# Looking up a top-k's keys with compare-and-multiply operations, and sharing a table's remainders between GpSimd and VectorE

## The edit

The lookup of before works on one block of 128 tokens and one side at a time: an equality of each place against 0 to 15 (128x2048), a multiplication by the key numbers (128x2048) and a reduction. After, the places of both blocks and both sides are made at once, and for each rank r of 16 one operation on 128x512 compares the places with r and multiplies by the r-th key number, into a plane of `keyed`; four reductions then sum over the planes.

For the first 48 tiles, VectorE makes the remainder of the second half of every odd tile (24 halves a layer) at fixed places within its own instruction order, and GpSimd makes the six other halves of every four tiles. VectorE's pass over tiles 40 to 47 behind the top-k is gone. SyncE's and TensorE's waits follow the new division.

```diff
+POOL_QUAD, DVE_QUAD = 6, 2
+EARLY_QUADS = GATE0 // 4
+SHARED_KEYS = ({(0, 4): 0, (1, 10): 1, (2, 12): 2, (3, 15): 3, (4, 14): 4}, {(1, 1): 5, (2, 4): 6, (3, 8): 7, (4, 7): 8})
+SHARED_PAIRS = ({(0, 0): 9, (1, 4): 10, (3, 0): 11, (4, 4): 12}, {(0, 4): 13, (2, 1): 14, (3, 5): 15})
+SHARED_PICKS, SHARED_SUMS, SHARED_LAST = {0: 16, 5: 17, 12: 18}, 19, 23
...
+        def early_lo(i, s, h):
+
+            if s % 2 and h:
+                return lo_dve, i * DVE_QUAD + 2 * (U0 - Q0) + (s + 1) // 2
+            return lo_pool, i * POOL_QUAD + 2 * Q0 + (1, 2, 3, 0, 4, 5, 6)[2 * s + h]
...
-                def u_lower(i):
+                def u_lower(i, early=False):
                     for s in range(4):
-                        for h in range(2):
+                        for h in range(1 if early and s % 2 else 2):
...
-                with pool.Fori(0, EARLY // 4) as i:
-                    u_lower(i)
+                with pool.Fori(0, EARLY_QUADS) as i:
+                    u_lower(i, early=True)
...
+                def shared_half(n):
+
+                    u_lower_half(n // 2, 1 + 2 * (n % 2), 1)
...
-                    for step in steps:
+                    for n, step in enumerate(steps):
                         for r in range(rows):
+                            if (n, r) in shared:
+                                shared_half(shared[n, r])
                             last = step(r)
                         settled(dve)
...
-                for b in range(TB):
-                    link(v.tensor_single_scalar(place_u[:, 0, :], pos[:, b, :], 4, op=ALU.logical_shift_right))
-                    link(v.tensor_single_scalar(place_u[:, 1, :], pos[:, b, :], 15, op=ALU.bitwise_and))
-                    link(v.tensor_copy(place_f, place_u))
-                    for s in range(2):
-                        link(v.tensor_tensor(
-                            eq, place_f[:, s, :].rearrange("p (n a) -> p n a", a=1).broadcast_to([P, PICKS, TOPK]),
-                            iota16.rearrange("p (a n) -> p a n", a=1).broadcast_to([P, PICKS, TOPK]), ALU.is_equal))
-                        side = i_topf[:, b, :, :].rearrange("p (h s) n -> p h s n", s=2)[:, :, s:s + 1, :]
-                        eq4 = eq.rearrange("p (h k) r -> p h k r", h=PH)
-                        link(v.tensor_tensor(eq4, eq4, side.broadcast_to([P, PH, TOPK, TOPK]), ALU.mult))
-                        link(v.tensor_reduce(chosen[:, s, b, :], eq, AX.X, ALU.add))
+                pos3 = posf.rearrange("p (m k) -> p m k", k=TOPK)
+                link(v.tensor_single_scalar(place_u[:, :, 0, :], pos3, 4, op=ALU.logical_shift_right))
+                link(v.tensor_single_scalar(place_u[:, :, 1, :], pos3, 15, op=ALU.bitwise_and))
+                link(v.tensor_copy(place_f, place_u.rearrange("p m s k -> p (m s) k")))
+                sides = i_topf.rearrange("p b k n -> p (b k) n")
+                for r in range(TOPK):
+                    if r in SHARED_PICKS:
+                        shared_half(SHARED_PICKS[r])
+                    last = v.scalar_tensor_tensor(
+                        keyed[:, r, :, :], place_f, float(r),
+                        sides[:, :, r:r + 1].broadcast_to([P, TB * HP, TOPK]), ALU.is_equal, ALU.mult)
+                link(last)
+                keyed_by_side = keyed.rearrange("p r (b h s) k -> p s b h k r", b=TB, s=2)
+                for n in range(4):
+                    shared_half(SHARED_SUMS + n)
+                    s, b = n // 2, n % 2
+                    last = v.tensor_reduce(chosen[:, s, b, :].rearrange("p (h k) -> p h k", k=TOPK),
+                                           keyed_by_side[:, s, b, :, :, :], AX.X, ALU.add)
+                link(last)
...
-                settled(dve)
-                with dve.Fori(EARLY // 4, GATE0 // 4) as i:
-                    u_lower(i)
+                for n in range(SHARED_LAST, 2 * EARLY_QUADS):
+                    shared_half(n)
```

More of the change, by code:

```diff
@@ L68 @@
 SUBKEYS = SPEC
-CAND, EQ, SCORES = 24576, 26624, 28672
+CAND, SCORES = 24576, 28672
+PLACE = 16128
 A0, B0, O0, Q0, U0, V0, TILES = 0, 8, 16, 24, 40, 168, 296
 OUT_ORDER = (6, 7, 4, 5, 0, 1, 2, 3)
-EARLY = 40
 GATE0, GROUPS = 48, 64
 GATE1 = GATE0 + GROUPS
-LO_POOL = 2 * (O0 + 8) + 2 * EARLY + 2 * GROUPS
+POOL_QUAD, DVE_QUAD = 6, 2
+EARLY_QUADS = GATE0 // 4
+LO_POOL = 2 * (O0 + 8) + POOL_QUAD * EARLY_QUADS + 2 * GROUPS
 LO_DVE = 2 * TILES - LO_POOL
@@ L82 @@
 FNET_SUMS, HYENA_SUMS, ATTN_SUMS = 2, 4, 2
-DVE_STEPS = 55
+DVE_STEPS = 42
+SHARED_KEYS = ({(0, 4): 0, (1, 10): 1, (2, 12): 2, (3, 15): 3, (4, 14): 4}, {(1, 1): 5, (2, 4): 6, (3, 8): 7, (4, 7): 8})
+SHARED_PAIRS = ({(0, 0): 9, (1, 4): 10, (3, 0): 11, (4, 4): 12}, {(0, 4): 13, (2, 1): 14, (3, 5): 15})
+SHARED_PICKS, SHARED_SUMS, SHARED_LAST = {0: 16, 5: 17, 12: 18}, 19, 23
 class Signal:
@@ L209, in hybrid_encoder @@
         cand = area(CAND, PH * TOPK * TOPK).rearrange("p (h a b) -> p h a b", h=PH, a=TOPK)
-        eq = area(EQ, PICKS * TOPK).rearrange("p (n r) -> p n r", r=TOPK)
         v_top = onef[:, 0:512].rearrange("p (b k n) -> p b k n", b=TB, k=HP)
@@ L216, in hybrid_encoder @@
         minus_j = chosenf[:, 0:SEQ]
-        place_u = onef[:, 0:256].bitcast(U32).rearrange("p (s n) -> p s n", s=2)
-        place_f = onef[:, 256:512].rearrange("p (s n) -> p s n", s=2)
+        posf = onef[:, 1792:2048].bitcast(U32)
+        place_u = area(PLACE, 512).bitcast(U32).rearrange("p (m s k) -> p m s k", s=2, k=TOPK)
+        place_f = onef[:, 0:512].rearrange("p (m k) -> p m k", k=TOPK)
+        keyed = area(CAND, TOPK * 2 * TB * PICKS).rearrange("p (r m k) -> p r m k", r=TOPK, k=TOPK)
         const_in = sig("const_in", 0)
@@ L335, in lo_count @@
             return lo_dve, 2 * (n - Q0) + h + 1
[L337 to L341, removed]
+        LO_G = 2 * Q0 + POOL_QUAD * EARLY_QUADS - 2 * GATE0
+        LO_T = 2 * (U0 - Q0) + DVE_QUAD * EARLY_QUADS - 2 * GATE1
+        LO_V = LO_T + 2 * P
+        def early_lo(i, s, h):
+            if s % 2 and h:
+                return lo_dve, i * DVE_QUAD + 2 * (U0 - Q0) + (s + 1) // 2
+            return lo_pool, i * POOL_QUAD + 2 * Q0 + (1, 2, 3, 0, 4, 5, 6)[2 * s + h]
         def crossed(tensor_tensor, b):
@@ L417, in stream @@
                         sp.dma_start(raw[:, s, :], table[l, j, :, :]).then_inc(raw_in[s].sem, 16)
[L419 to L422, removed]
+                with sp.Fori(1, EARLY_QUADS + 1) as i:
+                    for s in range(4):
+                        for h in range(2):
+                            signal, count = early_lo(i - 1, s, h)
+                            sp.wait_ge(*at(signal, l, count))
+                        sp.dma_start(raw[:, s, :], tab_u[l, i * 4 + s, :, :]).then_inc(raw_in[s].sem, 16)
                 with sp.Fori(GATE0 // 4 + 1, GATE1 // 4 + 1) as i:
@@ L785, in _, with u_tile @@
                 pe.wait_ge(*at(scores_dve, l, 2))
-                def u_tile(i, s, signal, offset):
+                def u_tile(i, s, signal=None, offset=0):
                     j = i * 4 + s
@@ L790, in u_tile @@
                     for h in range(2):
-                        pe.wait_ge(*at(signal, l, j * 2 + offset + h + 1))
+                        source, count = (signal, j * 2 + offset + h + 1) if signal else early_lo(i, s, h)
+                        pe.wait_ge(*at(source, l, count))
                         for k in range(4):
@@ L798, in u_tile, with u_product @@
                         last.then_inc(half_used.sem, 1)
-                def u_product(i, first, signal, offset):
+                def u_product(i, first=False):
                     for s in range(4):
@@ L803, in u_product @@
                             pe.wait_ge(*at(gelu_done, l, i * 2 + s // 2 - 1))
-                        u_tile(i, s, signal, offset)
+                        u_tile(i, s)
                 def gates(i, s, first):
@@ L832, in u_tail @@
                         u_tile(i, s, lo_dve, LO_T)
[L834 to L838, removed]
+                u_product(0, first=True)
+                with pe.Fori(1, EARLY_QUADS) as i:
+                    u_product(i)
                 pe.wait_ge(*at(topk_done, l, 1))
@@ L1513, in _, with u_lower_half, top16 @@
                 settled(dve)
-                def top16(values, indices, row, rows):
+                def u_lower_half(i, s, h):
+                    dve.wait_ge(*at(half_used, l, i * 8 + 2 * (U0 + s) + h - 3))
+                    dve.wait_ge(*at(hi_done, l, i * 8 + 2 * (U0 + s) + h + 1))
+                    v.tensor_tensor(half(tab_lo, s, h), half(raw, s, h), half(tab_hi, s, h).bitcast(F32),
+                                    ALU.subtract).then_inc(lo_dve.sem, 1)
+                def shared_half(n):
+                    u_lower_half(n // 2, 1 + 2 * (n % 2), 1)
+                def top16(values, indices, row, rows, shared):
                     steps = (lambda r: v.max(values(r)[:, 0:8], row(r)),
@@ L1528, in _ @@
                 for b in range(TB):
```

(5 more changed lines are left out.)

## The computation

```python
s = jnp.einsum('thpd,phkd->thpk', q, sub_keys).astype(jnp.float32)
s_top, i_top = lax.top_k(s, 16)                      # 8 heads, 2 sides, 128 keys a side
cand = (s_top[:, :, 0, :, None] + s_top[:, :, 1, None, :]).reshape(T, 8, 256)
cand_idx = (i_top[:, :, 0, :, None] * 128 + i_top[:, :, 1, None, :]).reshape(T, 8, 256)
best, pos = lax.top_k(cand, 16)
idx = jnp.take_along_axis(cand_idx, pos, axis=-1)    # the lookup of the keys
g = jax.nn.softmax(best, axis=-1)
a = gelu(einsum('thkd,td->thk', take(u_tab, idx), x))
out = einsum('thk,thkd->td', g * a, take(v_tab, idx))
```

## Baseline

| what | value |
|---|---|
| median of 3 runs | 2057.51 us (2055.43 to 2057.92) |
| profiled execution, its own time | 2052.14 us |
| its span in the trace | 2050.3 us |
| TensorE (PE) busy | 1958.4 us, 96% |
| VectorE (DVE) busy | 1320.7 us, 64% |
| ScalarE (ACT) busy | 1103.0 us, 54% |
| GpSimd (POOL) busy | 770.4 us, 38% |
| granted TensorE clock, mean | 0.988 of full |
| chain that ended last, by engine | PE 88%, DVE 5%, issue 3%, POOL 2% |

### Profiler output for the unedited kernel

The page is one execution under the profiler, slowest core; times in us unless marked ns, Lnnn a source line. Parts: engine busy times, 40 slices in busy tenths (PEclk is TensorE's granted clock), DMA queues, the critical chain, the costliest instruction groups (busy, mean ns, idle before and its releaser), DMA issues.

```text
span 2050.3 us, 43061 instructions
## 1 busy us (share of the span) xinstructions
PE 1958.4 (96%) x12792; PEld 1786.3 (87%) x12792; DVE 1320.7 (64%) x2869; ACT 1103.0 (54%) x2124; POOL 770.4 (38%) x553
## 2 busy tenths in 40 slices
PE   7989998999999999999998999989999999999997
PEld 6779997999999887888777799979999998878886
DVE  4655699666666665666546557986666666656665
ACT  4344454666665554555533454546666555555554
POOL 4433599576770000000054316995777600000000
PEclk9999999999999999999999999999999999999999
DMA  5215454444344556555522154544343455565555
GB/s 209 74 42 174 153 178 144 153 143 140 137 142 173 187 194 235 192 194 194 185 73 82 55 182 150 179 145 151 134 143 135 141 178 191 194 244 194 194 190 179
DMA packets 90470, 327.05 MB, mean 160 GB/s; under 512 B 10400, under 2 KB 11168, under 8 KB 89760
## 3 DMA queue, kind: packets, MB, share of 16 engines
q1 hardware_dynamic: 90400, 326.18, 46.0%
HBM read 325.09 MB, written 1.05 MB: 159 GB/s over the span
## 4 chain that ended last, share of the span: by engine, by line
PE 88%; DVE 5%; issue 3%; POOL 2%; DMA 1%; ACT 1%; SPq 1%; DVEq 0%; POOLq 0%; ACTq 0%
PE ps L795 12%; PE ps L796 12%; PE ps L797 12%; PE ps L868 11%; PE ps L871 11%; PE ps L870 11%; PE ps L814 6%; PE ps L768 2%; PE ps L771 1%; PE ps L770 1%; POOL tab_lo L1239 1%; DVE work L1345 1%; DMA raw<-tab_v 1%; PE ps L579 1%; PE ps L545 1%
## 5 line engine op out<-in xcount | busy, mean ns | idle before, releaser
L1239 POOL TENSOR_TENSOR tab_lo<-raw,tab_hi 128x512 fp32r<-128x512 f32 x416 | 586.3, 1425 | 262.0 <-ACT tab_hi L1071 181.2
L795 PE MATMUL ps<-x_lo,tab_hi 128*128 128x256 f32 x2048 | 591.8, 289 | 22.1 <-POOL tab_lo L1239 18.9
L797 PE MATMUL ps<-x_hi,tab_lo 128*128 128x256 f32 x2048 | 579.1, 283 | 0.0
L796 PE MATMUL ps<-x_hi,tab_hi 128*128 128x256 f32 x2048 | 579.0, 283 | 0.0
L1652 DVE TENSOR_TENSOR tab_lo<-raw,tab_hi 128x512 fp32r<-128x512 f32 x512 | 354.2, 692 | 280.0 <-ACT tab_hi L1166 276.2
L1071 ACT ACTIVATE tab_hi<-raw 128x512 fp32r<-128x512 f32 x504 | 317.5, 631 | 338.9 <-PE ps L797 334.4
L795 PEld LDWEIGHTS ps<-x_lo,tab_hi 128*128 128x128 f32 x2048 | 392.0, 191 | 25.7 <-POOL tab_lo L1239 25.4
L868 PE MATMUL ps<-tab_lo,w_hi 128*128 128x512 f32 x1024 | 400.6, 391 | 7.5 <-DVE w_lo L1660 7.5
L870 PE MATMUL ps<-tab_hi,w_hi 128*128 128x512 f32 x1024 | 399.8, 390 | 0.0
L871 PE MATMUL ps<-tab_hi,w_lo 128*128 128x512 f32 x1024 | 399.8, 390 | 0.0
L796 PEld LDWEIGHTS ps<-x_hi,tab_hi 128*128 128x128 f32 x2048 | 392.5, 192 | 0.0
(11 more groups left out here) (204 smaller groups left out, 2527.5 us busy)
## 6 DMA issues: line engine op xcount, KB each, us to landing
raw<-tab_u SPq DMA_DIRECT2D x256, 512.0 KB, 3.2
raw<-tab_v SPq DMA_DIRECT2D x256, 512.0 KB, 3.2
raw<-w_proj SPq DMA_DIRECT2D x68, 512.0 KB, 3.5
raw<-w_proj SPq DMA_DIRECT2D x16, 384.0 KB, 3.1
work<-cdft SPq DMA_DIRECT2D x3, 1536.0 KB, 9.5
work<-cfilter SPq DMA_DIRECT2D x3, 768.0 KB, 5.4
work<-sub_keys SPq DMA_DIRECT2D x2, 1024.0 KB, 5.5
work<-pmat SPq DMA_DIRECT2D x3, 352.0 KB, 6.2
```

Source lines behind the costliest of these rows:

```text
L795: mm(bank, hi, x_lo[:, 4 * h + k, :], start=(h + k == 0), stop=False)
L796: mm(bank, hi, x_hi[:, 4 * h + k, :], start=False, stop=False)
L797: last = mm(bank, lo, x_hi[:, 4 * h + k, :], start=False, stop=(h + k == 4))
L1239: tt(half(tab_lo, s, h), half(raw, s, h), half(tab_hi, s, h).bitcast(F32), ALU.subtract).then_inc(lo_pool.sem, 1)
```

## Measured

The kernel now needs 0.94% more time.

The kernel became slower: 2076.55 us (median of four runs, 2072.07 to 2078.51) against 2056.47 us for the kernel before beside it; the ratio is 1.0094, with a 95% interval of 1.0075 to 1.0114. The profiled execution took 2075.46 us, with a span of 2073.3 us. TensorE is busy for 1969.2 us (95%), VectorE for 1344.0 (65%), ScalarE for 1103.3 (53%), GpSimd for 725.5 (35%); the mean granted clock fell from 0.988 to 0.980.

The account below looks back on a forecast made before the run. TensorE, 96% busy, was taken as the bound. At most 9.4 us of starving plus about 1 us per layer, less 2 and 2 to 3 us, left about 6 per layer, 12 in all: 2045 us, range 2037 to 2055.

Parts of the forecast that it names:

- 9.4 us of starving per layer could go: From 310 to 354 us TensorE loses 9.4 us waiting for GpSimd's remainders; at most that could go per layer.
- VectorE's chain to the top-k's end stays about as long: VectorE's shorter lookup balances 23 remainders of about 0.7 us taken within the top-k, instead of 16 behind it.
- 26 us removed: In VectorE's lookup, eight long operations of 2048 elements, 3.35 us each, go per layer, about 26 us.
- 11 added for the sixteen operations: In VectorE's lookup, sixteen operations of 512 elements, about 0.7 us each, add 11 us per layer.
- 16 for 23 halves: VectorE takes 23 remainders of about 0.7 us within the top-k instead of 16 behind it.
- the 361 it went on with: The top-k was said to end at about 361 us, with GpSimd's fill of ones following.
- The reductions stay: In VectorE's lookup, the reductions were taken to remain while the long operations are replaced.
- only the fill of ones hangs on the top-k, for 2 to 3 us: GpSimd's 10.6 us fill delays its next remainder to about 372 us, TensorE being ready at 370; 2 to 3 us taken back.
- the strongest way to the other side: VectorE's late halves stop TensorE, 0.6 us for each of 48, costing 29 us; about 2074 us; chance of slower 0.08.
- The mechanism behind the long lookup's harm: Beside VectorE's 2048-element compares and multiplies, GpSimd's remainders take 1.96 us each, against 1.26 for a free one.

## Looking back

### Why the prediction was wrong

The kernel was forecast at 2045 us, 12 us faster, and took 2076.55 against 2056.47, a ratio of 1.0094. The main cause is that the shared remainders stretch VectorE's queue: in the first layer its best scores come 17.9 us later (327.3 instead of 309.4) and its picks 21.6 us later (375.4 instead of 353.8), and two other engines have fixed places in their own queues where they wait for exactly these and hold TensorE back: ScalarE with the exponential of the gates, GpSimd with its fill of ones. With both places eased (the exponential two quads of tiles later, the fill left out) the kernel took 2050.73 us, 0.998 of before. With the sharing alone and the old lookup the kernel took 2081.25 us (1.0132); with the new lookup alone 2062.81 (1.0039).

- **That 9.4 us of starving per layer could go.** This step failed. The starving was there (TensorE busy for 34.56 of the 44 us from 310 to 354), and TensorE's seven short waits for GpSimd did go. But ahead of the transposes of the picks TensorE then waited 4.1 us for VectorE's halves and 5.1 behind the exponential, 9.2 us and so as long as before. Nor could the lookup alone have gained the 9.4: with it TensorE came to tile 40 about 8 us sooner and stood there for 9.9 us in each layer, waiting for remainders that VectorE makes behind the top-k, and the kernel took 2062.81 us.
- **That VectorE's chain to the top-k's end stays about as long.** This step failed, and most of the loss hangs on it. By the prediction's own terms (26 us removed, 11 added for the sixteen operations, 16 for 23 halves) the top-k would end about 1 us later, at 355 us; the 361 it went on with has no working. It ended at 375.4. The sixteen operations were put at 0.7 us and took 1.2 in the changed kernel, 18.6 us in place of 11, because they were scaled from one that ran with GpSimd idle; in the kernel with the later exponential five of them ran in 3.09 us while GpSimd stood idle. "The reductions stay" was wrong too: they read planes 2 KB apart and took 3.9 us each in place of 2.29, 6.5 us a layer; with the planes laid out so that the summed elements are neighbours they took 2.28. The shared halves were put at 0.7 us each; the 23 ahead of the top-k's end kept VectorE busy for 23.6 us, about 1 us each, with 7.2 us of waits for ScalarE's rounded halves on top: in a queue with fixed places each half can be too early for VectorE or too late for TensorE.
- **That only the fill of ones hangs on the top-k, for 2 to 3 us.** For the fill the mechanism was right and the size was off. At the real end of the top-k the fill cost a wait of 7.1 us and 4.6 us at half clock; without the fill the kernel took 2059.41 us.
- **ScalarE's exponential was not in the prediction at all.** It needs the best scores, which VectorE makes ahead of the lookup: the lookup's saving comes too late for them, while 16 of the 24 shared halves come before them and took 16.8 us. ScalarE stood still for 6.0 us per layer at a fixed place in its queue, and TensorE for 5.1 with it, at half clock afterwards. With the exponential placed two quads of tiles later the kernel took 2065.79 us.
- **That the strongest way to the other side was halves that run late and stop TensorE**, at about 2074 us. The time came near in part by luck. The late queue and the fill behind it were named, but the price lay on the late halves, 29 us for both layers, and these cost 4.1 us per layer. The two waits for the top-k's results cost 12.1, one of them by way of ScalarE, and the half clock behind them about 4.
- The mechanism behind the long lookup's harm was read rightly: GpSimd and VectorE slow each other. A remainder on GpSimd took up to 3.32 us beside the 2048-element operations against 1.26 at the shortest. The Trainium skill (SBUF — State Buffer, Who interferes with whom) says that a VectorE instruction with two inputs in SBUF contends with a GpSimd instruction that reads SBUF, and that reductions don't contend; the traces agree, with 2.29 us for the old reductions while GpSimd worked. Short operations with two such inputs show it too, and there VectorE paid the most: 1.70 us each with GpSimd at work almost without a pause, against 0.68 for the shortest, while GpSimd's remainders took 1.60.

### What to carry to other kernels

A wait that the profile shows is worth its length only if nothing else ends at the same time: ask which queue the engine meets next, here VectorE's remainders of tile 40. Before work is put into an engine's queue ahead of a result, list every engine that waits for that result, and at which place of its own queue; an engine that is half idle can hold the bottleneck through a single early wait. And scale an operation's time only from a row with the same neighbours and the same strides: with strided operands these took one and a half times as long or more, and beside GpSimd two and a half times.

### What the runs showed of the hardware that was not expected

- Strided operands of VectorE cost time in float32: a sum over 16 elements that lie 2 KB apart took 3.57 to 3.94 us for 2048 elements, against 2.28 us for neighbours; an operation writing 512 elements 64 bytes apart took at least 1.01 us, against 0.68 for neighbours.
- Operations of VectorE with one input are held up by GpSimd as well: eight of 128 elements took 10.87 us while GpSimd filled memory, and 2.14 us in the kernel without the fill; the two integer operations of the old lookup took 1.2 to 1.3 us on 128 elements beside GpSimd's remainders, and 0.22 us each at 326.9 us in the kernel with the sharing alone, where GpSimd stood idle.
- After an idle time of 7.1 us TensorE ran for 4.6 us at 1.2 GHz, and after one of 5.1 us at a clock of 0.52 from 329.6 to 335 us. Behind a wait of 3.5 us, in the kernel with the exponential placed later, the clock was 0.50 from 333 to 338 us. The waits of up to 1.6 us in the kernel before show a clock of 1.00.
